# The ssm output moved between the c and h products, and its gelu ahead of the scan

## The diff under test

TensorE makes the ssm output Y(j-1) between the products c and h of step j instead of after the product b. VectorE does the gelu of step j-1 after it has multiplied c by h in step j and ahead of the scan of step j, instead of after the scan and the conv. ScalarE's program is as it was: in step j it copies u and c, makes the tap after VectorE's multiply, and then takes the square and the sigmoid of Y(j-1).

```diff
@@ pe_mixer
         gemm('c', j)
         if j == 0 and i > 0:
             pe_norm(K, w, pe, ('fin', i - 1), TILE_COLS[i - 1])
+        if j > 0:
+            pe_ssm_out(K, w, pe, i, j - 1, n)
         gemm('h', j)
         w.wait_ge(*T.at('a_u', i, j))
         w.wait_ge(*T.at('pk%d' % (j % 2), i, j))
@@
         pe_scan_in(K, w, pe, i, j, nch, W1v, uv)
         gemm('b', j)
-        if j > 0:
-            pe_ssm_out(K, w, pe, i, j - 1, n)
@@ dve_mixer
     for j in range(8):
         dve_conv_in(K, w, v, i, j)
+        if j > 0:
+            dve_gelu(K, w, v, i, j - 1)
         if j == 0:
             dve_state_in(K, w, v, i, segs)
         dve_scan(K, w, v, i, j, segs)
@@
         if j > 0:
-            dve_gelu(K, w, v, i, j - 1)
             if i > 0 and j < 5:
                 for k in range(4 * j - 4, 4 * j):
                     dve_final(K, w, v, i - 1, k)
```

## What the kernel has to compute

```python
def _layer(x, ...):
    z = rmsnorm(x) @ w_in                       # 2048 -> 8192
    b_a, c_a, h_a, u_b, gate_a, gate_b = split(z)
    conv_out = causal_dwconv(c_a * h_a, conv_a_w)       # 3 taps
    out_a = b_a * conv_out
    y_b = ssm_mixer(u_b)                        # diagonal complex recurrence, then real(C h) + d u
    y_b = gelu(y_b)
    out_b = y_b * sigmoid(y_b @ glu_w + glu_b)
    merged = sigmoid(gate_a) * (out_a @ proj_a) + sigmoid(gate_b) * (out_b @ proj_b)
    x = x + merged @ w_out
    ...                                          # rmsnorm, up, conv, silu gate, down, residual
```

## The kernel as it stood

| | |
|---|---|
| timed runs | 4385.45, 4879.63, 4987.67 us |
| profiled execution, its own time | 4399.53 us |
| its span on the slowest core | 4398.0 us |
| spans of the 8 cores | 4335.6 to 4398.0 us |
| TensorE busy | 3939.1 us, 90% of the span |
| VectorE busy | 2160.0 us, 49% |
| ScalarE busy | 1032.7 us, 23% |
| moved by DMA | 578.63 MB |

### Its profile

How to read it: one execution, slowest core, us unless ns; L and a number is a source line. 1 busy time by engine, 2 the same in 40 slices (tenths; PEclk the granted TensorE clock), 3 DMA queues, 4 the chain that set the end, 5 groups by cost and what they waited for, 6 DMA issues and landing times.

```text
span 4398.0 us, 72255 instructions; the slowest of 8 cores (4335.6 to 4398.0 us)
## 1 busy us (share of the span) xinstructions
PE 3939.1 (90%) x28740; PEld 2475.4 (56%) x28740; DVE 2160.0 (49%) x4819; ACT 1032.7 (23%) x1624; POOL 316.0 (7%) x412
## 2 busy tenths in 40 slices
PE   2566557599999999999999999999989999999997
PEld 1233333366666666665666666666656666666664
DVE  6174342675125666424841266663268313777612
ACT  4432333211113222210111132221011112333300
POOL 0000334400000000000000000000000000000000
PEclk8787778699999999999999999999999999999998
DMA  6656546667555555677975555557779665565554
GB/s 180 129 114 132 103 102 152 171 157 180 110 106 110 106 113 103 138 154 167 212 165 110 109 108 109 108 107 164 147 165 217 131 115 108 109 116 107 107 113 108
DMA packets 134604, 578.63 MB, mean 132 GB/s; under 512 B 36608, under 2 KB 39040, under 8 KB 100864
## 3 DMA queue, kind: packets, MB, share of 16 engines
q0 software_dynamic: 42192, 394.28, 48.0%
q1 hardware_dynamic: 64944, 170.53, 12.8%
q10 hardware_dynamic: 27136, 9.21, 1.1%
HBM read 932.95 MB, written 31.10 MB: 219 GB/s over the span
## 4 chain that ended last, share of the span: by engine, by line
PE 73%; DMA 13%; DVE 6%; ACT 3%; issue 2%; POOL 1%; ACTq 0%; SPq 0%; DVEq 0%; POOLq 0%
PE ps L577 35%; PE ps L576 35%; DMA MEM<-xpM 7%; DMA MEM<-xT 4%; PE ps L534 2%; ACT MEM L710 1%; DMA MEM<-ssmw 1%; DVE MEM L1661 1%; DMA MEM<-wu 1%; PE ps L614 0%; DMA MEM<-xpT 0%; PE ps L518 0%; PE ps L519 0%; DVE MEM L1476 0%; DVE MEM L1337 0%
## 5 line engine op out<-in xcount | busy, mean ns | idle before, releaser
L576 PE MATMUL ps<-MEM 128*128 128x356 bf16 (+2 forms) x11136 | 3368.8, 313 | 60.7 <-DVE MEM L1337 22.6
L577 PE MATMUL ps<-MEM 128*128 128x356 bf16 (+1 forms) x11136 | 3368.5, 315 | 0.0
L576 PEld LDWEIGHTS ps<-MEM 128*128 128x128 bf16 x11136 | 1092.8, 98 | 662.3 <-issue 68.4
L577 PEld LDWEIGHTS ps<-MEM 128*128 128x128 bf16 x11136 | 1076.5, 97 | 602.8 <-issue 1.4
L534 PE MATMUL ps<-MEM 128*128 128x512 bf16 x1536 | 383.2, 414 | 255.2 <-DMA MEM<-xpT 134.8
L948 ACT ACTIVATE MEM<-MEM,prm_s 128x712 f32<-128x712 f32 (+1 forms) x352 | 282.2, 827 | 736.8 <-DVE MEM L1616 442.4
L534 PEld LDWEIGHTS ps<-MEM 128*128 128x128 bf16 x1536 | 158.4, 105 | 466.6 <-issue 318.9
L1616 DVE TENSOR_TENSOR MEM<-ps,MEM 128x712 f32<-128x712 f32 (+3 forms) x440 | 247.0, 595 | 306.0 <-PE ps L577 306.0
L1756 POOL DMA_DIRECT2D MEM<-wpk x237 | 125.2, 528 | 3337.4 <-PE ps L577 3287.9
L1522 DVE TENSOR_TENSOR MEM<-ps,MEM 128x712 f32<-128x712 f32 (+1 forms) x96 | 86.7, 903 | 514.5 <-PE ps L577 514.5
L1537 DVE TENSOR_TENSOR MEM<-ps,MEM 128x712 f32<-128x712 f32 (+1 forms) x96 | 85.9, 895 | 417.2 <-PE ps L577 417.2
(11 more groups left out here) (158 smaller groups left out, 2010.9 us busy)
## 6 DMA issues: line engine op xcount, KB each, us to landing
MEM<-wpk POOLq DMA_DIRECT2D x186, 1536.0 KB, 11.7
MEM<-wpk POOLq DMA_DIRECT2D x48, 1408.0 KB, 11.8
MEM<-xpM SPq DMA_DIRECT2D x192, 256.0 KB, 4.0
MEM<-ssmw SPq DMA_DIRECT2D x24, 1280.0 KB, 10.1
MEM<-xpT POOLq DMA_DIRECT2D x48, 512.0 KB, 8.7
MEM<-xT SPq DMA_DIRECT2D x64, 356.0 KB, 7.6
MEM<-xT SPq DMA_DIRECT2D x8, 1424.0 KB, 29.9
yT<-MEM SPq DMA_DIRECT2D x32, 356.0 KB, 7.7
```

The costliest lines, as they stand in the source:

```text
L576: pe.matmul(K.psum[:, b:b + na], wr[:, off + 128 * k:off + 128 * k + 128], r[:, 0:na], start=k == 0, stop=k == nk - 1)
L577: m = pe.matmul(K.psum[:, b + 512:b + 512 + n - na], wr[:, off + 128 * k:off + 128 * k + 128], r[:, na:n], start=k == 0, stop=k == nk - 1)
```

## Forecast, written ahead of the run

The prediction took TensorE to bound the kernel, busy 139.38 of 144 us through the second tile's channel steps. From about 4390 us it summed 4390 + 179 + 42 - 5 = 4606 us, range 4550 to 4680 us.

## Timing with the edit

Change in run time: +4.7%.

The changed kernel takes 4586.11 and 4594.45 us, against 4385.45 and 4398.77 us before: the ratio is 1.0468, with a 95% interval of 1.0432 to 1.0503. The median of all four runs, 4785.16 us, holds two further runs (4975.87 and 5141.89 us) in which the cores of one die had a lower granted clock, as the two long runs of before did, and is left out of every comparison.

A forecast was written before the change was run, and what follows sets the result against it.

The forecast's parts named there:

- without the shared banks gelu would merely move within VectorE's slack: Mixer steps: with banks other than read, time stays near 4385 us; chance of any result within 2% was 0.04.
- the term for what comes back: Mixer: the earlier ssm output frees its packed tables sooner, which may give back some 5 us.
- The chain behind h: From end of h to scan input: multiply until tap starts, tap, square, gelu operations across the sigmoid; 8.50 us, TensorE idle.
- The idle term: TensorE idle ahead of the scan input, steps 1 to 7 of three tiles: 21 x 8.5 = 179 us.
- the clock term: Mixer steps: idle time may lower TensorE's granted clock; estimated at 2 us a step, 42 us.

## Afterwards

### Why the prediction was right in its cause, and which step failed

The forecast was 4606 us, 4.9% above before; the measured ratio is 1.0468 (1.0432 to 1.0503), the times 4586.11 and 4594.45 us. The cause that it named is the measured one. **The change makes TensorE stand idle 21 times, 191.4 us in all, before the scan input of a step, because that product takes the two PSUM banks of the previous step's ssm output, which are free only after a gelu that can start no earlier than the end of the product h; TensorE then works on at half clock for a while, which costs about another 50 us, and some 21 us of small waits vanish.** With gelu put ahead of the multiply of c by h, and all banks and TensorE's order left, the wait fell from 9.1 to 2.3 us a step and the kernel took 4416.51 us.

Two steps failed. The claim that without the shared banks gelu would merely move within VectorE's slack, at no cost, is wrong: with the banks put apart 2.3% of loss stayed. And the term for what comes back, 5 us, was put four times too small, and for the wrong reason: it measured 21 us.

Point by point:

- *The chain behind h is 8.5 us, all idle.* Nearly. Measured: 191.4 / 21 = 9.1 us; in a plain step of the second tile 8.79 us, the handovers between engines included, which the sum of durations lacked. The first such step of every tile has in addition a table load of 1.28 us ahead of the sigmoid, and the third tile's waits are somewhat longer. This term was 179 us and measured 191.4.
- *The idle time costs clock, 2 us a step, 42 us.* The mechanism held: in one step, read in stretches of 1.5 us, the granted clock is 0.50 of full speed, the level of 1.2 GHz, in the second half of a wait and for some 5.5 us of work behind it (2233.5 to 2238.9 us), and 1.00, 2.4 GHz, thereafter. The Trainium skill, "TensorE: Matmul & The Clock Gate", Part 1, says that the clock gate knows an idle state at half rate and a busy one at full rate; the trace agrees with it at 0.50 and 1.00. Measured: 42.9 us of slower work behind 18 waits, 2.4 us each, which makes about 50 us for 21. When 48 unused products filled the wait, the clock stayed at 1.00 in the steady steps of the second tile, and a step got 2.4 us shorter with 7.3 us more work in it. The time of the kernel fell only to a ratio of 1.0414.
- *Some 5 us come back, as the earlier ssm output frees its packed tables sooner.* This step failed, in size and in reason. TensorE's idle time of before in the mixers, 23.5 us, vanished but for 2.5 us, so the term measured 21 us. The wait on the packed tables was only 3.6 us of it over the whole span; most was spent on the scan (12.3 us) and on VectorE's multiply of c by h (10.5 us), which in the longer steps are ready in time.
- *If the banks were other than read, gelu would merely move within VectorE's slack and the time would stay near 4385 us.* This step failed. Read as it was, the bank assignment was right, but it doesn't carry the whole loss. With the ssm output moved to the banks of u the kernel still took 1.0229 times the time of before: TensorE waited 57.5 us for gelu at the next product u and 22.7 us for the scan at c (12.3 us before), and 31.8 us went into slower work. And with VectorE's order changed alone, the ssm output in its old place and its old banks, the ratio was 1.0591. VectorE has slack on average (it is busy 49% of the span), but none between the scan input and the product that next needs its banks.

That the total came out so near is in part luck. The idle term was 12 us too small and the clock term 8 us, and the term for what comes back was 16 us too small on the other side: 191.4 + 50 - 21 = 220 us, for 216 forecast. From the first scan input to the end the kernel takes 218.3 us more, averaged over the eight cores. On the slowest core of the profiled runs the span grew by only 186.4 us, since its prologue happened to end 33.8 us sooner: 220.2 us together.

So the two edits are each other's condition: VectorE's order alone is dearer than both together (1.0591 against 1.0468), and TensorE's order alone would, by the code, not run: the scan input would wait for a gelu that VectorE does only after the scan of that input. What makes both costly is that gelu was given a place behind the multiply, and so behind h, and ahead of the scan, on which the banks of the scan input hang.

### What to carry to other kernels

When a product is moved earlier in the order of TensorE, work out anew which group holds each PSUM bank at each step and which operation frees it: the move here turned a release that had some 12 us to spare (before, a gelu done at 2185.4 us and the next ssm output in its banks at 2197.4) into one with none. When work is moved ahead of something on VectorE, ask what stands behind it in the queue and who waits for that, and where the moved work's own inputs come from; with the gelu one multiply earlier the loss fell from 4.7% to under 1%. And add to the waits of TensorE the slower work behind them: here about a quarter of the waits' own length (50 us on 191), and more than a third of it where the waits were short (31.8 us beside 80.2 us idle, with the ssm output moved to the banks of u).

### What the runs showed of the hardware

- With the change, a wait of 8.8 us was followed by 5.5 us of work at half clock. With the ssm output moved to the banks of u, one of 2.30 us was followed by some 3 us. With gelu ahead of the multiply, one of 2.00 us was followed by a clock of 0.60, 0.50 and 0.77 in the next three stretches of 1.5 us, and the next one, of 1.99 us, left it at 1.00; of the 17 waits of 2.0 us on the slowest core of that run five were followed by half clock and twelve were not. With unused products filling most of the wait, the waits of 1.65 us that remained left the clock at 1.00. The length of a short wait thus doesn't tell what it costs, but many of them are not cheap: in the kernel with gelu first, 50.9 us of idle time came with 16.8 us of slower work.
- The last gelu operation, an elementwise product of 128x712 from PSUM that writes bf16 in another order of the columns, takes 3.34 us against 0.90 us of the multiply of c by h, which has the same number of elements, types and kinds of operands but keeps their order. It is the longest link of the chain. That the order of the columns makes the difference is not shown by a run.
- ScalarE's table load sits in the first sigmoid of each tile. Second tile, after:

```profile
2127.81 1.28 ACT L849 ACT_TABLE_LOAD   x1 [1.72 <-DVE MEM L1508]
2129.10 0.80 ACT L849 ACTIVATE MEM<-MEM 128x712 f32<-128x712 f32 x1
```

It was there before the change as well, three times, off TensorE's path; now it lengthens a wait. The Trainium skill, "ScalarE: Activation LUTs", section "What ACT_TABLE_LOAD costs", measured about 1283 ns for the load, which agrees with the 1.28 us here, and about 1380 ns for a drain beside it; here the sigmoid follows the load at once, and the idle time ahead of the load (1.72 us) is that of the steps without one (1.73 us), so no drain shows.
